# PEER expert rows: v gathered by slots eight turns behind u, instead of by tokens a tile behind u

## The diff under test

The v gathers now take the same form in turns as u: a turn of v is four slots of four groups of 32 tokens, eight turns (one chunk) behind the turn of u with the same number. The numbers of the experts are laid out for it in `eid_v` by 16 VectorE copies per tile. After every eight turns of u, ScalarE does the gelu of that chunk, VectorE multiplies it by the gates, copies it in 16 pieces into `coef_v` and multiplies it into one of two `Z` buffers, as stacked 32x32 diagonals. In the matmuls each partition block of 32 holds one slot of the same 32 tokens, so a matmul adds four slots at a time to one quarter of `acc`. TensorE's two transposes per tile, the diagonal copies of ScalarE, the memset of `Z` and the extra places of v near the end are gone. In the sample tile the four quarters of `acc` hold parts of the same sums, which are added by two last matmuls with `fold`.

```diff
@@ -2271,12 +2271,12 @@
     prefixed = lambda of: lambda names, credit=CREDIT: sems(names, credit, of)
     G = 4
     SPAN = SLOTS // G
-    RING_U, RING_V = 2, 2
+    RING_U, RING_V, CHUNK = 2, 2, 8
+    LAG, CHUNKS = CHUNK, SPAN // CHUNK
     G2 = 2 * HP
     LAST = NTP
     QUARTERS = P // NS
-    U_TURNS = lambda t: SPAN if t < LAST else NS // G
-    V_TURNS = lambda t: SPAN if t < LAST else NS // G
+    TURNS = lambda t: SPAN if t < LAST else NS // G
     FAR = (LAST + 3) * SPAN
     with ctx:
         S = sb("S", [P, G2, NK])
@@ -2287,26 +2287,23 @@
         hot = S[:, :, :].rearrange("p c n -> p (c n)").rearrange("p (s x) -> p s x", x=TOPK)
         num, ef = sb("num", [P, 2, SLOTS]), sb("ef", [P, SLOTS])
         eid, gate = [sb(f"eid{u}", [P, SLOTS], U32) for u in range(2)], [sb(f"gate{u}", [P, HP, TOPK]) for u in range(2)]
-        eid_s = sb("eid_s", [P, NS], U32)
-        eidT = [sb(f"eidT{u}", [P, P], U32) for u in range(2)]
+        eid_s, gate_s, fold = sb("eid_s", [P, NS], U32), sb("gate_s", [P, NS]), sb("fold", [P, NS])
         d, ex, sm = sb("d", [P, HP, TOPK]), sb("ex", [P, HP, TOPK]), sb("sm", [P, HP])
         iota, held = sb("iota", [P, TOPK]), sb("held", [P, 1])
         x, h = sb("x", [P, D]), sb("h", [P, D])
         ub = [[sb(f"ub{u}_{e}", [P, D]) for e in range(G)] for u in range(RING_U)]
         vb = [[sb(f"vb{u}_{e}", [P, D]) for e in range(G)] for u in range(RING_V)]
         act_in, gl, coef = sb("act_in", [P, SLOTS]), sb("gl", [P, SLOTS]), sb("coef", [P, SLOTS])
-        gl_s = sb("gl_s", [NS, SLOTS])
-        Z = sb("Z", [P, 4, NS, NS])
+        eid_v, coef_v = [sb(f"eid_v{u}", [P, G, SPAN], U32) for u in range(2)], sb("coef_v", [P, G, CHUNK])
+        Z = [sb(f"Z{u}", [P, G, CHUNK, NS]) for u in range(2)]
         g, y = sb("g", [P, D]), sb("y", [P, D])
         ss, ms, rt, rstd = sb("ss", [P, 1]), sb("ms", [P, 1]), sb("rt", [P, 1]), sb("rstd", [P, 1])
         acc = [ps(f"acc{u}", [P, 512]) for u in range(2)]
 
         xp = ps("xp", [P, D])
-        pe_t, pc_t = xp[:, 512:640], xp[:, 0:P]
 
         s = sems("constants_loaded S_loaded steps steps2 chosen diff_ready exp_ready sum_ready sum_inverted")
-        own = sems("zeroed dotted gelu_ready coef_ready eid_turned eidT_ready coef_turned Z_ready v_used "
-                   "eid_s_ready gl_s_ready x_loaded x_copied h_loaded "
+        own = sems("dotted gelu_ready coef_ready coef_spread Z_ready v_used spread sample_spread parts_copied folded x_loaded x_copied h_loaded "
                    "h_added squares_summed mean_ready root_ready rstd_ready y_ready stored", 0)
         each = lambda name, n: sems(" ".join(f"{name}{u}" for u in range(n)), 0)
...
         FULL = 16 * G
-        v_late = sems("v_late0 v_late1", 0)
-
-
-        LATE = (LAST - 1) * SPAN + 12
-        v_places = [(vb[u], v_loaded[u]) for u in range(RING_V)] + [(ub[u], v_late[u]) for u in range(RING_U)]
-        v_place = lambda n: n % RING_V if n < LATE else (n - LATE) % len(v_places)
-        v_uses = lambda n: sum(v_place(k) == v_place(n) for k in range(n + 1))
+        taken = lambda t, j: slice(j * G, j * G + G)
+        slots = lambda t, j, e: slice(j * G + e, j * G + e + 1)
+        chunk = lambda j: slice(j // CHUNK * CHUNK * G, (j // CHUNK + 1) * CHUNK * G)
 
         with nc.Block() as block:
             @block.sync
...
                 def rows_of_u():
                     for t in range(LAST + 1):
-                        for j in range(U_TURNS(t)):
+                        for j in range(TURNS(t)):
                             n = t * SPAN + j
                             yield n - 3
                             if j == 0:
                                 pool.wait_ge(s.chosen, t + 1 + CREDIT)
                                 if t == LAST:
-                                    pool.wait_ge(own.eid_s_ready, QUARTERS)
+                                    pool.wait_ge(own.sample_spread, 2 * QUARTERS)
                             if n >= RING_U:
                                 pool.wait_ge(own.dotted, n - RING_U + 1)
                             for e in range(G):
-                                at = (eid_s if t == LAST else eid[t % 2])[:, j * G + e:j * G + e + 1]
-                                pool.indirect_dma_start(ub[n % RING_U][e][:, :], None, a.peer_u, bass.IndirectOffsetOnAxis(ap=at, axis=0)
+                                pool.indirect_dma_start(ub[n % RING_U][e][:, :], None, a.peer_u,
+                                                        bass.IndirectOffsetOnAxis(ap=(eid_s if t == LAST else eid[t % 2])[:, slots(t, j, e)], axis=0)
                                                         ).then_inc(u_loaded[n % RING_U], 16)
 
                 def rows_of_v():
                     for t in range(LAST + 1):
-                        for j in range(V_TURNS(t)):
+                        for j in range(TURNS(t)):
                             n = t * SPAN + j
-                            yield n + SPAN - 2.5
-                            if j == 0:
-                                pool.wait_ge(own.eidT_ready, t + 1)
-                            if LATE + RING_V <= n < LATE + RING_V + RING_U:
-                                pool.wait_ge(own.dotted, LAST * SPAN + U_TURNS(LAST))
-                            elif n >= LATE + RING_V:
-                                pool.wait_ge(own.v_used, n - len(v_places) + 1)
-                            elif n >= RING_V:
+                            yield n + LAG - 2.5
+                            if j == 0 and t < LAST:
+                                pool.wait_ge(own.spread, G * G * (t + 1))
+                            if n >= RING_V:
                                 pool.wait_ge(own.v_used, n - RING_V + 1)
-                            rows, loaded = v_places[v_place(n)]
                             for e in range(G):
-                                token = e * NS + j if t < LAST else e * 8 + j
-                                pool.indirect_dma_start(rows[e][:, :], None, a.peer_v,
-                                                        bass.IndirectOffsetOnAxis(ap=eidT[t % 2][:, token:token + 1], axis=0)
-                                                        ).then_inc(loaded, 16)
-
-                pool.memset(Z[:, :, :, :], 0.0).then_inc(own.zeroed, 1)
+                                at = eid_s[:, slots(t, j, e)] if t == LAST else eid_v[t % 2][:, e, j:j + 1]
+                                pool.indirect_dma_start(vb[n % RING_V][e][:, :], None, a.peer_v,
+                                                        bass.IndirectOffsetOnAxis(ap=at, axis=0)
+                                                        ).then_inc(v_loaded[n % RING_V], 16)
+
                 in_time(rows_of_u(), rows_of_v())
...
+                        dve.wait_ge(s.chosen, k + 1 + CREDIT)
+                        if k < LAST:
+                            if k > 1:
+                                dve.wait_ge(own.v_used, (k - 1) * SPAN)
+                            by_turn = eid[k % 2].rearrange("p (j s) -> p s j", s=G)
                             for q in range(QUARTERS):
-                                dve.tensor_copy(eid_s[q * NS:(q + 1) * NS, :], eid[k % 2][0:NS, q * NS:(q + 1) * NS]).then_inc(own.eid_s_ready, 1)
-                        yield k * SPAN + 0.14
-                        dve.wait_ge(own.eid_turned, k + 1)
-                        if k > 1:
-                            dve.wait_ge(own.v_used, (k - 1) * SPAN)
-                        dve.tensor_copy(eidT[k % 2][:, :], pe_t).then_inc(own.eidT_ready, 1)
+                                for e in range(QUARTERS):
+                                    dve.tensor_copy(eid_v[k % 2][q * NS:(q + 1) * NS, e, :], by_turn[e * NS:(e + 1) * NS, q, :]).then_inc(own.spread, 1)
+                        else:
+                            for q in range(QUARTERS):
+                                rows, cols = slice(q * NS, (q + 1) * NS), slice(q * NS, (q + 1) * NS)
+                                dve.tensor_copy(eid_s[rows, :], eid[k % 2][0:NS, cols]).then_inc(own.sample_spread, 1)
+                                dve.tensor_copy(gate_s[rows, :], gate[k % 2].rearrange("p h k -> p (h k)")[0:NS, cols]).then_inc(own.sample_spread, 1)
 
                 def dots():
...
                                 dve.wait_ge(own.x_copied, t + 1)
-                                if t:
-                                    dve.wait_ge(own.gelu_ready, t)
+                            if t and j % CHUNK == 0:
+                                dve.wait_ge(own.gelu_ready, n // CHUNK - CHUNKS + 1)
...
+                def coefficients():
+                    for t in range(LAST + 1):
+                        gates = gate_s if t == LAST else gate[t % 2].rearrange("p h k -> p (h k)")
+                        for j in range(0, TURNS(t), CHUNK):
+                            m_, cols = (t * SPAN + j) // CHUNK, chunk(j)
+                            yield t * SPAN + j + CHUNK - 0.15
+                            if j == 0:
```

(125 more changed lines are left out.)

25 lines of the change are left out of this document (4 added, 21 removed).

## What the kernel has to compute

```python
def block(xb):                       # 128 tokens
    q = (xb @ w_pq).reshape(PEER_BLOCK, PEER_HEADS, 2, PEER_QDIM // 2)
    s = jnp.einsum('thpe,pke->thpk', q, sub_keys).astype(jnp.float32)
    s1, i1 = lax.top_k(s[:, :, 0], PEER_TOPK)
    s2, i2 = lax.top_k(s[:, :, 1], PEER_TOPK)
    cand = (s1[..., :, None] + s2[..., None, :]).reshape(PEER_BLOCK, PEER_HEADS, PEER_TOPK * PEER_TOPK)
    cidx = (i1[..., :, None] * N_KEYS + i2[..., None, :]).reshape(PEER_BLOCK, PEER_HEADS, PEER_TOPK * PEER_TOPK)
    best, j = lax.top_k(cand, PEER_TOPK)
    eidx = jnp.take_along_axis(cidx, j, axis=-1).reshape(PEER_BLOCK, PEER_HEADS * PEER_TOPK)
    gate = jax.nn.softmax(best, axis=-1).reshape(PEER_BLOCK, PEER_HEADS * PEER_TOPK)
    u = u_tab[eidx]
    a = jax.nn.gelu(jnp.einsum('td,tkd->tk', xb, u).astype(jnp.float32), approximate=False) * gate
    return jnp.einsum('tk,tkd->td', a.astype(xb.dtype), v_tab[eidx])
```

## Baseline

| | |
|---|---|
| time, median of 3 | 5194.77 us |
| profiled execution, its own time | 5194.44 us |
| its span in the profile | 5192.8 us |
| busy: TensorE, VectorE, ScalarE, GpSimd | 3294.4, 2503.8, 594.0, 2113.5 us |
| DMA | 1567.68 MB, mean 302 GB/s |
| queue of the gathers | 1110.68 MB, 54.4% of 16 engines' span |
| chain that ended last | DMA 22%, TensorE 18%, VectorE 13%, GpSimd 12%, issue 7% |

### Its profile

One profiled execution on the slowest core, in us unless ns is written; L12 is line 12 of the kernel. 1 busy time (PEld: TensorE's weight loads), 2 busy tenths in 40 slices (PEclk: granted clock), 3 DMA queues, 4 the chain that ended last, 5 costly groups with the idle time before them and its releaser, 6 DMA issues.

```text
span 5192.8 us, 53205 instructions
## 1 busy us (share of the span) xinstructions
PE 3294.4 (63%) x16918; PEld 1700.9 (33%) x16918; DVE 2503.8 (48%) x6026; ACT 594.0 (11%) x1574; POOL 2113.5 (41%) x2221
## 2 busy tenths in 40 slices
PE   6699656798688657876865666666643373433345
PEld 3355335576567443222322222222211041100000
DVE  2011233644213576656556666566676554455520
ACT  1000122322000100001001222222200010000000
POOL 0000100100000144666665555555565654567766
PEclk8899876999799878988987888788866556655557
DMA  5912543301445697999999999999999999999999
GB/s 200 318 58 74 181 130 93 90 19 33 165 150 173 225 345 292 411 411 404 413 410 397 396 397 376 379 398 396 378 374 404 408 411 414 412 404 408 395 373 361
DMA packets 579444, 1567.68 MB, mean 302 GB/s; under 512 B 72537, under 2 KB 241721, under 8 KB 577322
## 3 DMA queue, kind: packets, MB, share of 16 engines
q0 software_dynamic: 305664, 1110.68, 54.4%
q1 hardware_dynamic: 218586, 351.88, 19.4%
q10 hardware_dynamic: 54960, 102.27, 5.8%
HBM read 1495.59 MB, written 117.67 MB: 311 GB/s over the span
## 4 chain that ended last, share of the span: by engine, by line
DMA 22%; PE 18%; DVE 13%; POOL 12%; issue 7%; SPq 3%; ACT 1%; ACTq 0%; another core or an unknown queue 0%; DVEq 0%; POOLq 0%
DMA peer_ub<-in_peer_u,peer_eid 12%; DVE peer_ub L2529 8%; POOL peer_ub L2409 6%; DMA peer_vb<-in_peer_v,peer_eidT 5%; POOL peer_vb L2428 5%; PE peer_acc L2653 4%; PE peer_bank L2101 4%; PE peer_bank L1237 2%; SPq L1545 2%; PE peer_bank L2129 1%; PE peer_psc L1252 1%; DMA peer_arena<-in_w_out 1%; PE peer_bank L2153 1%; POOL peer_ub L2428 1%; PE peer_psc L2104 1%
## 5 line engine op out<-in xcount | busy, mean ns | idle before, releaser
L2529 DVE CUSTOM_DVE_ANT_0 peer_ub<-peer_ub,peer_xp 128x1024 f32<-128x1024 f32 x1056 | 1228.7, 1216 | 717.0 <-DMA peer_ub<-in_peer_u,peer_eid 675.8
L2409 POOL DMA_INDIRECT peer_ub<-in_peer_u,peer_eid x1024 | 996.4, 973 | 1228.2 <-DVE peer_act_in L2529 582.3
L2653 PE MATMUL peer_acc<-peer_vb,peer_Z 128*32 128x512 f32 x4000 | 764.7, 879 | 895.5 <-DMA peer_vb<-in_peer_v,peer_eidT 894.9
L2428 POOL DMA_INDIRECT peer_vb<-in_peer_v,peer_eidT x1000 | 971.8, 972 | 508.8 <-issue 274.5
L2653 PEld LDWEIGHTS peer_acc<-peer_vb,peer_Z 128*32 128x32 f32 x4000 | 124.8, 139 | 1288.1 <-DMA peer_vb<-in_peer_v,peer_eidT 1018.5
L268 PE MATMUL proj_acc<-w_in,xT 128*128 128x436 f32 x1152 | 428.1, 535 | 42.4 <-DMA w_in<-in_w_in 39.1
L2101 PE MATMUL peer_bank<-peer_arena 128*128 128x256 f32 (+1 forms) x1152 | 356.3, 462 | 84.2 <-issue 55.3
L1237 PE MATMUL peer_bank<-ident,peer_arena 128*128 128x128 f32 x1024 | 219.2, 320 | 162.8 <-DVE peer_arena L1422 130.1
L268 PEld LDWEIGHTS proj_acc<-w_in,xT 128*128 128x128 f32 x1152 | 221.0, 192 | 249.3 <-issue 244.2
L2101 PEld LDWEIGHTS peer_bank<-peer_arena 128*128 128x128 f32 x1152 | 222.5, 195 | 211.3 <-issue 190.5
L488 POOL TENSOR_TENSOR lat_ytmp<-lat_y,lat_ytab 128x192 f32<-128x192 f32 x36 | 21.7, 602 | 639.6 <-DMA lat_ytab<-in_rope_dil 637.4
(11 more groups left out here) (406 smaller groups left out, 4125.8 us busy)
## 6 DMA issues: line engine op xcount, KB each, us to landing
peer_arena<-in_gate_blocks SPq DMA_DIRECT2D x72, 512.0 KB, 3.3
peer_arena<-in_cache_mla ACTq DMA_DIRECT2D x256, 144.0 KB
peer_arena<-in_cache_mla SPq DMA_DIRECT2D x256, 144.0 KB
out<-in_cache_dil ACTq DMA_DIRECT2D x8, 4088.0 KB, 86.9
peer_arena<-in_query_blocks SPq DMA_DIRECT2D x48, 512.0 KB, 6.7
peer_arena<-in_cache_dil SPq DMA_DIRECT2D x144, 128.0 KB, 11.2
peer_ub<-in_peer_u,peer_eid POOLq DMA_INDIRECT x1024
peer_vb<-in_peer_v,peer_eidT POOLq DMA_INDIRECT x1000
```

The source lines that it names most:

```text
L2409: pool.indirect_dma_start(ub[n % RING_U][e][:, :], None, a.peer_u, bass.IndirectOffsetOnAxis(ap=at, axis=0)).then_inc(u_loaded[n % RING_U] ...
L2428: pool.indirect_dma_start(rows[e][:, :], None, a.peer_v, bass.IndirectOffsetOnAxis(ap=eidT[t % 2][:, token:token + 1], axis=0)).then_inc(l ...
L2529: ins = dve.tensor_tensor_reduce(out=ub[n % RING_U][e][:, :], in0=ub[n % RING_U][e][:, :], in1=xp[:, :], scale=1.0, scalar=0.0, op0=ALU.mu ...
L2653: mm = pe.matmul(acc[c][e * NS:(e + 1) * NS, :], Z[:, e, j, :], rows[e][:, c * 512:(c + 1) * 512], start=(j == 0), stop=(j == V_TURNS(t) - 1))
```

## On the chip

Change in run time: +0.19%.

The changed kernel takes 5203.05 us (5194.3 to 5215.26), the kernel before 5192.5 us (5180.74 to 5204.09), medians of 20 runs each; the ratio is 1.0019 with a 95% interval of 1.0011 to 1.0027. It is slower by 10 us, 0.2%. The prediction had 5125 us, range 5080 to 5190.

A forecast was written before the change was run, and what follows sets the result against it. The prediction took the DMA engines as the bound where the change acts. First tile +55 us and v-only tail -126 us gave -71 us, with only a few us of VectorE's new work showing: 5125 us, range 5080 to 5190.

The forecast's parts named there:

- the first tile: Stretch gathering u alone, 340 us: 24 more v turns enter, using 70 us of unused DMA time; it grows by 55 us.
- the end with v alone: Tail after u's gathers end: shrinks from 35 turns in 191 us to about 10 in about 65 us, -126 us.
- the steady tiles: Middle 2917 us with u and v both gathered: DMA sets the pace at share 1.03, 400 GB/s; no change in the sum.
- only a few us of it on the path: VectorE's new work, about 130 us of chunk work plus 20 us of copies, mostly hidden because dots wait for DMA.
- The rival named in the prediction: VectorE's handoff with gelu stalls u's two-place ring in all 33 chunks: 200 us against 71 won, 5320 us; slower 0.12.
- The ceiling of 105 us: Most the change can win: all three gather stretches, 1337 MB, at 400 GB/s take 3343 us against 3448 us.
- the forecast 71: Net gain over the whole kernel in us: first tile +55, v-only tail -126, sum -71.

## Looking back

### Why the prediction was wrong

The prediction's sum was: the gathers of u end 55 us later, because 24 turns of v move into the first tile; the end with v alone shrinks by 126 us; the steady tiles stay; so 71 us faster. Measured was 10 us slower.

**The end with v alone: right.** It went from 182.0 us to 62.4 us, -120 for -126.

**The first tile: right in kind, too small.** The gathers of u end 74 us later, not 55. The unused DMA time was counted from 35 us before the first dot, where no rows were used yet. From the first dot the tile took 292.9 us at 316 GB/s, so at 400 GB/s some 61 us were unused, and not all of it could be used: with the chunk work left out and the arena moved back (the two costs named next) the tile still ran at 389 GB/s.

**The steady tiles: wrong, and this is the main cause.** The step that failed is "only a few us of it on the path", said of VectorE's new chunk work because VectorE was busy 60% and waited for DMA. Tiles 2 to 8 took 2908 us for 2853 us, which ate the whole gain: the shorter lag won 45 us at the two ends, and 53 us were lost between them, in tiles 2 to 8 with the sample tile. There are two costs, of about 30 and about 20 us:

- VectorE's chunk work (28 to 34 us). With the gate products, the 16 copies and Z left out after the first two chunks the kernel took 5175 us for 5203 us, and 5146 us for 5180 us where the arena was moved back. The copies make most of it: with them alone left out it took 5170 us. The block of 6.6 us is not spread over the turns: it falls between the dots of two turns, in front of the choosing of experts. The wait for DMA is not there: before the first dot behind a chunk boundary VectorE had been idle 1.6 us on average in the kernel before, and 0.4 us were left. The interval between turns there rose from 15.2 to 18.8 us; it was 16.1 us without the chunk work and 20.0 us with the copies made twice. VectorE's busy time grew by 160 us (2503.8 to 2663.7), and about a fifth of that showed. The rival named in the prediction (the block stalls u's two-place ring) had the right mechanism, with 200 us for the cost, six to seven times too much: of a block of 6.6 us 3.6 us show at the boundary, and a part of those comes back in the turn behind it, which took 10.4 us for 11.8 us.
- The arena's address (19 to 25 us). This no step of the prediction had. The change frees and takes tiles, and thereby shifts the arena, the large tile into which most streams beside the experts load, from a multiple of 512 bytes to 384 bytes past one. Moving it back by one unused tile of 128 bytes took the changed kernel from 10.5 us over the kernel before to 8 us under it; moving it off by 384 bytes in the kernel before took that from 5188 to 5213 us. Most of it lies in prompt tiles 6 and 7: 882 and 864 us in the changed kernel, 884 and 865 us in the one before. The DMA engines are full there either way and move 393 GB/s or 401.

The ceiling of 105 us was computed as if a full DMA share always delivered 400 GB/s; a share says that engines are occupied, not with what. Leaving out the chunk work and moving the arena together gave 5146 us, 47 us less than before in the span of the profiled executions (42 us by the medians, 33 to 62 us by the interval of the ratio, from four runs): that is what the shorter lag is worth here. That is 24 us short of the forecast 71: 14 us in the first tile, 7 us at the end, and 4 us in the tiles between.

Of three other explanations two fell and one is small. The new order of rows (32 tokens by four slots) costs nothing: with the rows of one token per gather again the kernel took 5202 us. The wait for ScalarE's gelu is a small part: VectorE waited 22 us for it in tiles 2 to 8 together, and with the copies alone left out these tiles took 2883 us, where with the wait, the products and Z left out as well they took 2878 us. Hiding that wait by putting the chunk work one turn later made the kernel slower, 5261 us, for TensorE then waited 218 us for Z. And the lag does not itself slow the steady tiles much: with chunk work and address out of the way they took 2859 us at the short lag. Yet the chunk work costs less where the lag is long: with all else of the change kept and a lag of 32 turns these tiles took 2891 us, for 2908 us at the short lag and 2875 us in the kernel before with its arena moved off in the same way; whether that is the gelu wait or the less urgent Z is open.

### What to carry to other kernels

An engine at 60% that "waits for DMA" has slack on average, not at every point: add up what it does between two uses of a two-place ring, in program order, and compare that with the wait just there (here a block of 6.6 us, against 1.6 us of idle time on average). Before a layout change is judged, compare the addresses of all large DMA targets in both kernels; a spare tile that puts them back is a one-line control, and without it a change is charged for a shift that it did not mean. Compare variants that were not run together through a kernel that ran beside each. And read a run with a surprising total by stage: the kernel with the copies made twice looked as fast as the changed one, 5200 us for 5203 us, only because its spare tile had moved the arena back as well; against the changed kernel with the arena moved back the doubled copies cost 15 us.

### What the runs showed of the hardware

A move of a large DMA target in SBUF by 128 bytes, or by 384, with no instruction changed, was worth 0.4% and 0.5% of the whole kernel (ratio to the kernel before 1.0019 to 0.9982, and 5188 to 5213 us). A small table behind the arena moved with it. In tiles 6 and 7 of the kernel before, the streams' packets of 4096 bytes took 160.3 ns on average at the one address and 164.2 ns at the other; those of 1024 bytes 46.3 ns and 48.0 ns; and the row packets of the gathers, whose own targets had not moved, 163.3 ns and 166.1 ns. So the gathers pay too; that they share the engines with slower streams would explain it, but was not isolated. Not all sizes pay: in tiles 2 to 5, where the move was worth only 3 to 4 us, most packets of the streams have 1152 bytes, and they took 53.3 ns and 53.4 ns. The two addresses tried are 0 and 128 bytes past a multiple of 256, as well as 0 and 384 past one of 512; which of them matters was not told apart.

The Trainium skill, page "DMA: Bandwidth & Descriptors", section "How a descriptor splits into AXI transactions", says that a descriptor is cut into transactions of 256 bytes which start at multiples of 256, so that for one that starts elsewhere the bytes between the boundary and its start are fetched unused and still cost beats of the bus. Here it was the place written to that moved. If the rule is carried over to writes, the runs agree in direction: the streams' packets of 1024 and 4096 bytes are longer by 1.7 to 3.9 ns when the arena is off such a multiple. That the rule is the cause here was not shown.

In all these kernels the row buffers of the gathers lie 128 bytes past a multiple of 256 themselves. The change moved them too, by 768 bytes, which is a multiple of 256; moving them onto one was not tried.
